# The latent part of one projection moved ahead of the context's norm in a two-layer hybrid diffusion block

## The edit

The eight 128-row steps of projection 2's latent part are taken out of the projection and made into a new step `pre`, in two parts of four: part 0 stands before the sums of squares of the context, part 1 behind them and before the root. They accumulate in G0 (512 columns); ScalarE copies that bank into the first 512 columns of `kT[:, 1]` after it has read `lr` out. Projection 2 itself is then on the 256 context columns only. The second layer's `z` tiles use the two G banks in swapped order (first G1, then G0).

```diff
@@ build_order
             order.append(("head", L, w, 1, 0))
+            if w:
+                order.append(("pre", L + 1, 0))
             steps("sq", 1, range(KT))
             if w:
+                order.append(("pre", L + 1, 1))
                 order.append(("keep", 1, 1))
             order.append(("rstd",) + nxt + (1,))
             steps("nrm", 1, range(KT))
@@ Plan
-                    units = [f"G{g % 2}"]
+                    units = [f"G{(g + L) % 2}"]
                     g += 1
+            elif kind == "pre" and e[2] == 0:
+                units = ["G0"]
@@ TensorE
-                    project(A[PLAN.acc[e]], n0, in_banks(tokens(L, name)), H).then_inc(chunk_used, 1)
+                    ranges = [(SEQ, TOK, SEQ)] if e[1:] == (1, 2) else in_banks(tokens(L, name))
+                    project(A[PLAN.acc[e]], n0, ranges, H).then_inc(chunk_used, 1)
+                elif kind == "pre":
+                    n, ks = PLAN.n0[("proj", L, 2)], range(4 * e[2], 4 * e[2] + 4)
+                    unit_free(e)
+                    lo_wait(pe, n)
+                    for k in ks:
+                        h_wait(pe, L, 0, 0, k)
+                        m = split_matmul(G[0], n, [(0, SEQ, 0)], k, H, k == 0, k == KT - 1)
+                    m.then_inc(full["pre"], 1)
@@ ScalarE, read-out of lr
                         act.activation(half(lrT, 1), half(src, 1), ACT.Copy).then_inc(free[f"A{PLAN.acc[e]}"], 1)
+                        if L:
+                            act.wait_ge(full["pre"], 2)
+                            act.activation(kT[:, 1, 0:SEQ], G[0][:, 0:SEQ], ACT.Copy).then_inc(free["G0"], 1)
                         high(n0 + RING)
@@ ScalarE, read-out of the others
-                    if e[2] > 1:
+                    if e[1:] == (1, 2):
+                        dst, src = kT[:, 1, SEQ:TOK], A[PLAN.acc[e]][:, SEQ:TOK]
+                    elif e[2] > 1:
                         dst, src = by_bank(dst, T), out_banks(PLAN.acc[e], T)
```

More of the change, by code:

```diff
@@ L346 @@
 FOUR_UNITS = ("N1", "N0", "G0", "G1")
-FULL = ("z", "turn", "suffix", "dstate", "four", "gate", "score", "o", "msq", "mean")
+FULL = ("pre", "z", "turn", "suffix", "dstate", "four", "gate", "score", "o", "msq", "mean")
 class Plan:
```

## What the kernel has to compute

```python
for i in range(DEPTH):
    h_lat = modulate(rmsnorm(x,  g_mix_pre[i]), mod_lat[0], mod_lat[1])
    h_ctx = modulate(rmsnorm(xc, g_mix_pre[i]), mod_ctx[0], mod_ctx[1])
    if last:
        s_f, s_b = context_states(h_ctx, w_in[i], ...)   # (h @ w_in[:, :STATE_COLS]): k, v, lr
    else:
        y_ctx, s_f, s_b = token_mixer(h_ctx, ...)
        xc = xc + mod_ctx[2] * rmsnorm(y_ctx, g_mix_post[i])
        xc = ffn_sublayer(xc, ...)
    y_lat, _, _ = token_mixer(h_lat, *mix_w, s_f, s_b)   # p = h @ w_in, then GLA | Fourier | conv
    x = x + mod_lat[2] * rmsnorm(y_lat, g_mix_post[i])
    x = ffn_sublayer(x, ...)

# in the mixer, for the decay gates of each direction
logg = log_sigmoid(lr @ w_dec + b_dec) / GLA_TAU
```

## Where the time went without the edit

| what | before |
|---|---|
| median of the three times | 1620.67 us |
| the profiled execution, its own time | 1622.28 us |
| its span in the profile | 1620.5 us |
| TensorE (PE) busy | 1550.8 us, 96% |
| VectorE (DVE) busy | 837.2 us, 52% |
| ScalarE (ACT) busy | 568.4 us, 35% |
| GpSimd (POOL) busy | 591.8 us, 37% |
| share of the chain that ended last: PE | 87% |
| mean granted clock | 0.99 |

### Profiler output for the unedited kernel

The page is one execution under the profiler, slowest core; times in us unless marked ns, Lnnn a source line. Parts: engine busy times, 40 slices in busy tenths (PEclk is TensorE's granted clock), DMA queues, the critical chain, the costliest instruction groups (busy, mean ns, idle before and its releaser), DMA issues.

```text
span 1620.5 us, 23009 instructions
## 1 busy us (share of the span) xinstructions
PE 1550.8 (96%) x9124; PEld 1387.0 (86%) x9124; DVE 837.2 (52%) x1279; ACT 568.4 (35%) x917; POOL 591.8 (37%) x309
## 2 busy tenths in 40 slices
PE   5999999999999999999999979999988999999997
PEld 2899999886899999999998769888877888888886
DVE  2576887546757326651466764366545321221237
ACT  4644215425534214431243255423424322231221
POOL 0532212244425325562354223331241544444441
PEclk9999999999999999999999999999999999999999
DMA  9544441345321221221224142541260322232321
GB/s 371 193 169 156 157 139 39 138 154 195 117 78 53 78 78 53 78 79 52 78 68 145 49 156 91 175 135 68 95 252 18 104 97 98 94 101 91 104 81 62
DMA packets 52910, 183.93 MB, mean 114 GB/s; under 512 B 5522, under 2 KB 10514, under 8 KB 48852
## 3 DMA queue, kind: packets, MB, share of 16 engines
q1 hardware_dynamic: 46674, 168.85, 30.0%
q10 hardware_dynamic: 6146, 13.83, 2.5%
HBM read 171.13 MB, written 11.53 MB: 113 GB/s over the span
## 4 chain that ended last, share of the span: by engine, by line
PE 87%; DVE 4%; DMA 3%; ACT 3%; POOL 1%; issue 1%; SPq 1%; ACTq 0%; DVEq 0%; POOLq 0%
PE A L1035 58%; PE A L1287 8%; PE N L1287 4%; PE G L1287 4%; DMA raw<-stream 2%; PE G L1342 1%; PE A L1221 1%; PE A L1215 1%; PE G L1190 1%; DMA raw<-modw 1%; PE G L1149 1%; PE A L1183 1%; PE G L1056 1%; PE N L1203 1%; PE A L1229 1%
## 5 line engine op out<-in xcount | busy, mean ns | idle before, releaser
L973 POOL TENSOR_TENSOR w_lo<-raw,w_hi 128x1024 fp32r<-128x1024 f32 (+2 forms) x163 | 384.5, 2362 | 666.5 <-ACT w_hi L1369 629.4
L1035 PE MATMUL A<-h_hi,w_hi 128*128 128x512 f32 (+2 forms) x1264 | 414.7, 359 | 23.5 <-POOL h_lo L1018 12.0
L1035 PE MATMUL A<-h_lo,w_hi 128*128 128x512 f32 (+2 forms) x1264 | 404.1, 350 | 0.0
L1035 PE MATMUL A<-h_hi,w_lo 128*128 128x512 f32 (+2 forms) x1264 | 404.0, 350 | 0.0
L1369 ACT ACTIVATE w_hi<-raw 128x1024 fp32r<-128x1024 f32 (+2 forms) x163 | 167.2, 1028 | 383.9 <-PE A L1035 333.9
L1035 PEld LDWEIGHTS A<-h_hi,w_hi 128*128 128x128 f32 x1264 | 235.1, 190 | 70.4 <-POOL h_lo L1018 18.0
L1035 PEld LDWEIGHTS A<-h_hi,w_lo 128*128 128x128 f32 x1264 | 237.0, 190 | 21.7
L1035 PEld LDWEIGHTS A<-h_lo,w_hi 128*128 128x128 f32 x1264 | 237.3, 190 | 21.1 <-issue 0.5
L1035 PE MATMUL A<-g_hi,w_hi 128*128 128x384 f32 (+2 forms) x480 | 146.2, 347 | 3.8 <-DVE g_lo L1860 2.0
L1035 PE MATMUL A<-g_lo,w_hi 128*128 128x384 f32 (+2 forms) x480 | 145.2, 345 | 0.0
L1035 PE MATMUL A<-g_hi,w_lo 128*128 128x384 f32 (+2 forms) x480 | 145.0, 345 | 0.0
(11 more groups left out here) (317 smaller groups left out, 2659.1 us busy)
## 6 DMA issues: line engine op xcount, KB each, us to landing
raw<-stream SPq DMA_DIRECT2D x150, 512.0 KB, 3.3
mraw<-modv SPq DMA_DIRECT2D x38, 512.0 KB, 4.0
mraw<-modw SPq DMA_DIRECT2D x14, 1024.0 KB, 6.9
raw<-pairs SPq DMA_DIRECT2D x18, 512.0 KB, 4.7
raw<-modw SPq DMA_DIRECT2D x6, 1024.0 KB, 14.7
x<-x_keep ACTq DMA_DIRECT2D x4, 1536.0 KB, 13.7
raw<-stream SPq DMA_DIRECT2D x16, 384.0 KB, 3.1
bg<-modv SPq DMA_DIRECT2D x10, 512.0 KB, 3.4
```

What stands on the lines that cost most here:

```text
L973: pool.tensor_tensor(lo, like_chunk(n, raw[:, n % RAW, 0:WIDTH[n]]), hi.bitcast(F32), ALU.subtract).then_inc(lo_done, 1)
L1035: m = pe.matmul(dst[:, at:at + t1 - t0], a, b[:, k, t0:t1], start=(first and p == 0), stop=(last and p == 2))
```

## Forecast, written ahead of the run

TensorE was taken to bound the kernel except in the context's norm. +1.75 - 1.6 + 0.3 gave about half a microsecond slower; with a possible 2.5 us of low clock, 1.7 us in all: 1622.4 us, range 1618.0 to 1626.0.

## Measured

Run time stayed within half a per cent, up by 0.15%.

| what | before | after |
|---|---|---|
| median of 20 runs | 1620.36 us | 1622.51 us |
| range of the runs | 1617.36 to 1623.18 us | 1620.32 to 1625.46 us |
| ratio after / before | | 1.0015, 95% interval 1.0008 to 1.0022 |
| the profiled execution: own time, span | 1622.28, 1620.5 us | 1622.52, 1620.7 us |

The change costs 2.15 us by the medians. The page of the changed kernel shows little of it: all busy times stay within 2 us.

A forecast was written before the change was run, and what follows sets the result against it.

The forecast's parts named there:

- Part 0 ahead of the sums delays the context's norm by 2.75 us.: In the context's norm: half the latent product, placed first, delays sums, root and norm by about 2.75 us.
- Part 1 lies in the wait of 2.59 us and costs nothing: Before the context's heads: the other half, about 2.75 us, falls in TensorE's wait of 2.59 us, at no cost.
- the clock, if it stays high in the context's heads, gives about 1 us back: In the context's heads: a high clock returns about 1 us, so the first decay tiles begin about 1.75 us later.
- Of the 5.5 us that projection 2 saves only about 1.6 count; some 3.5 us become a wait for banks.: Behind projection 2: decay tiles need the first two's banks, so 1.6 of 5.5 us counts, some 3.5 us becomes waiting.
- ScalarE's extra copy: In the second layer's decay chain: the copy may lengthen it by up to 0.5 us; the sum takes 0.3.
- A wait of this length brings the low clock again, with better than even odds, at 2.5 us.: In projection 3, behind the new wait: some 5 us at half clock, costing about 2.5 us, better than even odds.
- The sum.: Whole kernel: +1.75 - 1.6 + 0.3, about half a microsecond slower; with the low clock's odds, 1.7 us in all.
- The strongest way to the other side: Second layer's decay chain keeps clear of TensorE, clock holds: 5.5 less 1.75 us won, about 1616.9 us; no separate chance.

## Afterwards

### Why the prediction came out right, and which term was off

The prediction was 1622.4 us, 1.7 us more than before, with a range of 1618.0 to 1626.0; measured were 1622.51 us, 2.15 us more, a ratio of 1.0015. The main cause of the measured outcome is that the work taken out of projection 2 had been hiding the decay tiles' chain (the work of VectorE and ScalarE behind each tile, at whose end the tile's bank comes free). Projection 2 fell from 8.5 to 3.1 us, but the third and fourth decay tiles then waited 0.67 and 2.24 us for the banks of the first two, and projection 3 began 0.57 us later than before instead of some 3.5 us sooner. With these two tiles in two other, free banks, and nothing else altered, the changed kernel was faster than the one before (ratio 0.9985, interval 0.9975 to 0.9995), and the fifth decay tile came 5.68 us sooner than in the changed kernel. The same banks in the kernel before gained nothing that can be measured (1.0006, interval 0.9997 to 1.0016).

Step by step:

- *Part 0 ahead of the sums delays the context's norm by 2.75 us.* Right: the first sum begins at 957.70 instead of 954.97 us. The price showed alone when both parts stood behind the sums and the tiles had their own banks: the fifth tile came 2.67 us sooner than with the banks alone, and the kernel took 0.9966 of the time of before (interval 0.9953 to 0.9979).
- *Part 1 lies in the wait of 2.59 us and costs nothing; the clock, if it stays high in the context's heads, gives about 1 us back.* Right: the first context matmul begins 2.74 us late without a wait, and the first tiles only 1.94 us late, so 0.8 us came back; the granted clock from 965 to 967 us is 1.00 where it was 0.50.
- *Of the 5.5 us that projection 2 saves only about 1.6 count; some 3.5 us become a wait for banks.* Right in what counts. From the first tiles' begin to projection 3 it took 9.28 us where it had taken 10.65, so 1.37 us counted, against the 1.3 that are left of 1.6 after the 0.3 allowed for ScalarE's extra copy. The waits that the timeline names are 2.9 us together, and another 1.1 us went because the third and the fourth tile no longer ran as a pair: two tiles one right behind the other take 1.06 us together, and each alone took 1.12. The chain grew by 0.1 us only (8.17 us from the tiles' begin to the last reading, 8.07 before).
- *A wait of this length brings the low clock again, with better than even odds, at 2.5 us.* It came, and this term was mis-sized: projection 3 took 10.10 us instead of 8.55, 1.55 us more. The forecast had put 5 us at half clock; by the windows (0.60 and 0.54 in two stretches of 2 us) it was about 3.4. With five throw-away matmuls in the wait, projection 3 began at the same distance and took 8.54 us, so the clock is shown to follow the wait. It is the trace that shows it; the time of that kernel (ratio 1.0012, interval 1.0002 to 1.0022) can't be told from that of the changed one.
- *The sum.* 0.57 us of later begin and 1.55 us of clock give 2.12 us, which the trace still has at the second layer's first Fourier matmul (2.16 us). The medians differ by 2.15 us at the end, with an interval of 1.3 to 3.6. The forecast's 1.7 is 0.45 us and half of 2.5 us: the clock weighed by even odds, though its chance was called better than even. With the clock's fall counted whole it would have been 2.95 us, and without it 0.45. So a term too large was counted by half, and the nearness of the number is in part luck. So is that the time itself came within 0.1 us: the 20 runs put the kernel before at 1620.36 us, 0.31 less than the three from which the forecast started.

The strongest way to the other side that the prediction named was a decay chain that keeps clear of TensorE, with 3.75 us won. The run with the free banks made that condition true, and its trace won 3.57 us over the kernel before. So that reading had the right size for another kernel than this one.

The Trainium skill, in "TensorE: Matmul & The Clock Gate", section "HAM oscillation — how this bites in real kernels", tells of kernels in which waits between bursts of matmuls send TensorE back to its lower clock, so that the next burst starts slow. This case's trace agrees in kind: waits of 0.67 and 2.24 us, then a granted clock of 0.60 and 0.54 and a projection 1.55 us longer. Near 1200 us, in the same trace, it stayed at 1.00 behind a wait of 2.5 us.

Open is why the clock fell about one tile sooner when both parts stood behind the sums (that tile took 2.07 us instead of 1.12), though its two waits were as long, 0.67 and 2.25 us. And the two profiled spans are only 0.2 us apart, mostly because the kernel before ran a stretch near 1205 us at a granted clock of 0.66 and the changed one at 1.00, worth 1.64 us. Of six kernels that have the change three lost clock in that stretch and three did not, and both kernels without it did, so that this is unconnected with the change was not shown.

### What to carry to other kernels

Before you take work out of a stretch, ask what it was hiding there: measure the distance from the begin of the chain beside it to its end, and the gain stops where the work gets shorter than that. Here the chain of two tiles lasts 8.1 us, the work over it fell from 8.5 to 3.1, and more banks for the tiles, not less work, opened the way. A filler that goes ahead of a step on the critical path costs its full length (2.7 us here), so it belongs behind that step. And price a new wait of TensorE together with the matmuls that follow it: 2.9 us of waiting cost another 1.5 us.

### What the runs showed of the hardware

- TensorE's granted clock fell from 2.4 to 1.2 GHz behind a wait of 2.24 us, which had one of 0.67 us and a tile of 1.12 us ahead of it. With ten throw-away matmuls (4.5 us) or five (2.4 us) in the longer wait it stayed at 1.00.
- A wait of such a length doesn't bring the low clock each time: near 1200 us the clock fell behind waits of 1.8 to 3.0 us in five traces and stayed at 1.00 behind 1.4, 2.5 and 2.6 us in three.
- Two decay tiles one right behind the other (33 rows, 512 columns each, on different rows) took 1.06 us together, and one alone took 1.12 us. A wait between the two costs its own length and almost a whole tile more.
- A matmul of 128x256 on plain float32 (`one_d`, with the high part read as float32) stands in the trace as two entries and took 0.45 to 0.47 us; matmuls of the same columns on the rounded type (`fp32r`) followed each other every 0.12 us in the context's heads. The size has to be read for the type, not for the shape alone.
- The Trainium skill's page "PSUM — Partial Sum Buffer", section "Summary: rules for kernel authors", has a matmul aim at another bank than the one that is being read. Four banks instead of two for the decay tiles did that here, and took both waits away: the fifth tile came 5.68 us sooner than in the changed kernel.
